# Moving rows of a two-layer decoder trunk begin 8 to 48 bytes further on, sublayer by sublayer

## The edit

The two lists of offsets are changed, and nothing else. The input rows of the first four sublayers begin 32, 16, 48 and 8 bytes further on, those of the fifth where they were, those of the sixth 32 bytes earlier (160 for 192); the fifth's mixed rows share the sixth's room and move with them. The hidden rows of the feed-forward blocks begin 16, 32, 48 and, in the last, 32 bytes further on. The rows stay 1,280 bytes apart and are read in the same order.

```diff
-U_AT = (0, 0, 0, 0, 0, 192)
-HID_AT = (0, 0, 0, 128)
+U_AT = (32, 16, 48, 8, 0, 160)
+HID_AT = (16, 32, 48, 160)
```

## The computation

```python
for i in range(DEPTH):                                    # DEPTH = 2
    g = norm_gains[i]
    y = swiglu(rms_norm(h, g[0]), ffn_w_gate[i, 0], ffn_w_up[i, 0], ffn_w_down[i, 0])
    h = h + 0.5 * rms_norm(y, g[1])
    u = rms_norm(h, g[2])
    y = mixer_ab(u, ...) if i % 2 == 0 else mixer_cd(u, ...)   # projections in and out, heads between
    h = h + rms_norm(y, g[3])
    y = swiglu(rms_norm(h, g[4]), ffn_w_gate[i, 1], ffn_w_up[i, 1], ffn_w_down[i, 1])
    h = h + 0.5 * rms_norm(y, g[5])
return h[:, N_META:]

def swiglu(x, w_gate, w_up, w_down):
    return (jax.nn.silu(x @ w_gate) * (x @ w_up)) @ w_down
```

## Baseline

| | before |
|---|---|
| time, median of 2 runs | 1083.81 us (1083.79 to 1083.83) |
| span of the profiled execution | 1081.8 us |
| PE busy | 1069.1 us (99%) |
| PE weight load busy | 1040.2 us (96%) |
| VectorE busy | 704.9 us (65%) |
| ScalarE busy | 545.2 us (50%) |
| granted TensorE clock | 9 of tenths in all 40 slices (9 is 90% or more) |
| HBM | 165 GB/s over the span |
| chain that ended last | PE 88%, VectorE 6%, ScalarE 2%, DMA 2% |

### One profiled run, no edit

The page is one execution under the profiler, slowest core; times in us unless marked ns, Lnnn a source line. Parts: engine busy times, 40 slices in busy tenths (PEclk is TensorE's granted clock), DMA queues, the critical chain, the costliest instruction groups (busy, mean ns, idle before and its releaser), DMA issues.

```text
span 1081.8 us, 19375 instructions
## 1 busy us (share of the span) xinstructions
PE 1069.1 (99%) x8599; PEld 1040.2 (96%) x8599; DVE 704.9 (65%) x780; ACT 545.2 (50%) x635; POOL 1.6 (0%) x13
## 2 busy tenths in 40 slices
PE   9999999999999999999999999999999999999997
PEld 8999999999999999999999999999999899999986
DVE  6755654488997777665547765564488868766552
ACT  5644443477555765433545634334465766544441
POOL 0000000000000000000000000000000000000000
PEclk9999999999999999999999999999999999999999
DMA  9656556858751445655553655455643344666451
GB/s 316 198 186 189 185 169 165 162 117 193 149 167 45 154 143 172 191 164 176 176 188 119 207 183 182 160 180 181 195 142 117 117 134 161 194 192 212 160 175 40
DMA packets 173072, 180.02 MB, mean 166 GB/s; under 512 B 7508, under 2 KB 165804, under 8 KB 172988
## 3 DMA queue, kind: packets, MB, share of 16 engines
q1 hardware_dynamic: 172668, 177.66, 54.3%
q10 hardware_dynamic: 320, 1.11, 0.3%
HBM read 177.05 MB, written 1.71 MB: 165 GB/s over the span
## 4 chain that ended last, share of the span: by engine, by line
PE 88%; DVE 6%; ACT 2%; DMA 2%; issue 1%; SPq 0%; DVEq 0%; ACTq 0%
PE ps L1819 23%; PE ps L1821 23%; PE ps L1820 23%; PE ps L1925 5%; PE ps L1908 2%; PE ps L1910 2%; PE ps L1909 2%; PE ps L1856 2%; PE ps L1892 1%; PE ps L1853 1%; PE ps L1857 1%; PE ps L2050 1%; DMA a_dram<-dN 1%; DVE w_lo L1195 1%; ACT w_hi L733 1%
## 5 line engine op out<-in xcount | busy, mean ns | idle before, releaser
L1819 PE MATMUL ps<-u,w_hi 128*128 128x272 f32 (+1 forms) x1648 | 472.4, 287 | 1.4 <-DVE w_lo L1195 1.0
L1821 PE MATMUL ps<-u,w_hi 128*128 128x272 f32 (+1 forms) x1648 | 468.5, 284 | 0.0
L1820 PE MATMUL ps<-u,w_lo 128*128 128x272 f32 x1296 | 371.4, 287 | 0.0
L1195 DVE TENSOR_TENSOR w_lo<-raw,w_hi 128x2048 fp32r<-128x2048 f32 (+1 forms) x129 | 285.7, 2237 | 80.2 <-ACT w_hi L733 80.2
L1819 PEld LDWEIGHTS ps<-u,w_hi 128*128 128x128 f32 x1648 | 310.2, 188 | 3.5 <-ACT yT L862 1.2
L1821 PEld LDWEIGHTS ps<-u,w_hi 128*128 128x128 f32 x1648 | 310.2, 188 | 0.0
L733 ACT ACTIVATE w_hi<-raw 128x2048 fp32r<-128x2048 f32 (+1 forms) x129 | 240.2, 1871 | 124.6 <-PE ps L1821 122.9
L1820 PEld LDWEIGHTS ps<-u,w_lo 128*128 128x128 f32 x1296 | 244.1, 188 | 0.3
L1821 PE MATMUL ps<-hid,w_hi 128*128 128x272 f32 x528 | 151.3, 287 | 0.0
L1819 PE MATMUL ps<-hid,w_hi 128*128 128x272 f32 x528 | 151.3, 286 | 0.0
L1820 PE MATMUL ps<-hid,w_lo 128*128 128x272 f32 x528 | 151.3, 286 | 0.0
(11 more groups left out here) (353 smaller groups left out, 1182.4 us busy)
## 6 DMA issues: line engine op xcount, KB each, us to landing
raw<-ffn_w_up SPq DMA_DIRECT2D x33, 1024.0 KB, 5.4
raw<-ffn_w_gate SPq DMA_DIRECT2D x32, 1024.0 KB, 5.4
raw<-ffn_w_down SPq DMA_DIRECT2D x24, 896.0 KB, 5.0
raw<-ab_w_in SPq DMA_DIRECT2D x16, 1024.0 KB, 14.0
raw<-ffn_w_down SPq DMA_DIRECT2D x12, 1024.0 KB, 5.1
raw_far<-ffn_w_gate SPq DMA_DIRECT2D x11, 1024.0 KB, 5.1
raw_far<-ffn_w_up SPq DMA_DIRECT2D x11, 1024.0 KB, 5.3
raw<-cd_w_in SPq DMA_DIRECT2D x9, 1024.0 KB, 5.5
```

The source lines that it names most:

```text
L1195: dve.tensor_tensor(dst, src, w_hi[:, n % NW, 0:rows(n) * CB].bitcast(F32), ALU.subtract)\
L1819: pe.matmul(o, wh, rhs_hi[:, kk, tok], start=first and kk == 0, stop=False)
L1820: pe.matmul(o, wl, rhs_hi[:, kk, tok], start=False, stop=False)
L1821: ins = pe.matmul(o, wh, rhs_lo[:, kk, tok], start=False, stop=last and kk == rows(n) - 1)
```

## Timing with the edit

Change in run time: +1.6%.

The changed kernel took 1101.38 us (median of 2 runs, 1100.9 to 1101.85) against 1083.81 us: a ratio of 1.0162, 95% interval 1.0133 to 1.0192. That is 17.6 us more, within 2%, and slower beyond doubt.

A forecast was written before the change was run, and what follows sets the result against it. The prediction took TensorE, busy for 99% of the span, to bound the kernel wherever the change acts. It added 2 us for the offsets to 1083.8 us, giving 1086 us, range 1064 to 1126 us.

The forecast's parts named there:

- The count of 6,864 matmuls: Matmuls reading moved rows: 4 x 1,056 gate and up, 864 first mixer, 192 second's output, 3 x 528 down projections.
- the outcome within 2%: Whole kernel: time changes by no more than 2% either way; chance 0.55.
- the prediction's own sum: Whole kernel: 1083.8 us before plus 2 us for the shifted row starts, 1086 us.
- the term for the start itself: TensorE's moving reads: pieces of 8 or 16 bytes, one extra at most, 0 to 1.7 ns each, 0 to 10 us.
- The way to a slower kernel: TensorE's moving reads: 64-byte fetches, one more per shifted row, 34 to 68 us, 1118 to 1152 us; slower by over 2%: 0.30.
- The way to a faster kernel: TensorE's matmuls: other starts avoid a present clash, 3 ns each, 21 us, 1063 us; faster by over 2%: 0.15.

## Looking back

### Why the prediction was right within its range and wrong in its main term

**Main cause.**
**What held.** TensorE bounds the kernel wherever the rows are read, and nothing else was to be looked at: its busy time rose by 19.7 us and the span by 18.3, while VectorE and ScalarE, which write the moved rows, kept their times to 0.3 us. The count of 6,864 matmuls that read moved rows left out the 264 of the last down projection, where the moved rows are the stationary operand: they slowed by 4.4 ns each, 1.2 us in all. The time lay in the range of 1064 to 1126 us, and the outcome within 2%, taken as likeliest, came out with 1.6%, but close to its edge. In part that was luck: the prediction's own sum reached 1094 us at most, and what lay above it in the range stood for a mechanism that did not occur.

**The step that failed** is the term for the start itself: "the offsets cost one piece at most: 0 to 1.7 ns", 0 to 10 us, with 2 us put in the sum. It measured 17.6 us, 1.1 to 4.4 ns for each matmul. (6,864 times 1.7 ns is 11.7 us, so the bound of 10 us was also set short of its own working.) The step rested on a reading that could not carry it: in the kernel before every stage of one width runs at the same distance between rows and weights, so its trace says nothing of what another one costs. Absence of a sign in the rows was taken for a small cost.

**The way to a slower kernel** was forecast as one more piece for each shifted row, if TensorE fetched rows in pieces of 64 bytes: 34 to 68 us. The direction came true, the mechanism did not: rows moved by whole 64 bytes, which add no piece, took 1101.6 us, as slow as the change.

**The way to a faster kernel** was the right kind of cause with the wrong sign: "a clash at the present start which other starts avoid". There is such a dependence, and the start of the kernel before was the best of those tried there, with one equal: 123.3 ns against up to 126.7, and 123.3 again with the weights 32 bytes on.

**What the skill says beside this.** The Trainium skill, "TensorE: Matmul & The Clock Gate", section "Step-by-step: what each phase is for", gives TensorE two independent read ports, one for the streaming operand and one for the weights. Two ports there may be, but in these runs the pace depends on where the one read begins relative to the other, so the two reads affect one another. The Trainium skill, "SBUF — State Buffer", section "Specifications (TRN2)", has lines of 16 bytes with a penalty for each crossing; that rule gives no cost for a start moved by 64 bytes, which measured 2.0 ns a matmul, so it does not explain that cost.

**What stays open.** Which distances are good was not mapped for the 272-column stages. The same distance did not always give the same pace: with all rows 32 bytes on and the weights in place, the first and fourth sublayers' gate and up stages ran at 126.6 ns, the third's at 125.3, and a series of matmuls repeated at the end of a run took 125.2 ns for 124.5. The pace can also change within a stage: in that run the fourth's began at 125.3 ns and went on at 126.7 once two matmuls of a norm's sum had come between (at 607.3 us); in the changed kernel the third's, 48 bytes on, began at 123.3 ns and went on at 124.4 behind the same two (at 404.2 us). So the distance does not fix the pace alone; the moment at which a run of matmuls begins, or what went before, takes part, and no run shows which.

### What to carry to other kernels

Where TensorE is busy throughout with matmuls that each load new weights, the place of the moving rows against the weights is a parameter: here it was worth up to 4% of a stage, with no wait in the profile to show it, only in the time from one matmul's start to the next. Before a layout is changed, note that time for each stage, and keep row start less weight start as it was, or try some others on purpose. To tell an alignment cost from a clash between two reads, move both by the same amount: an alignment cost stays, a clash goes away.

### What the runs showed of the hardware that was not expected

- The pace of fp32r matmuls depends on the distance between row start and weight start, and in series of matmuls with the other engines idle it came back after 256 bytes: row 128 bytes on and weights 128 bytes on both gave 125.6 ns, row 64 on and weights 192 on 124.5 and 124.6 ns. One series repeated differed by 0.7 ns, and a return after 128 bytes already is not excluded.
- The sign counts. In the 272-column stages of the feed-forward sublayers a row 32 bytes on against the weights took 125.3 to 126.7 ns, 32 bytes back 123.3, no more than in place.
- At the best distance that ran, 272 columns took 123.3 ns and 256 took 113.3, at a granted clock of 1.00 and with a weight load for each matmul. The Trainium skill, "TensorE: Matmul & The Clock Gate", section "Wait — 56ns, not 53.3ns?", has for back-to-back matmuls columns over 2.4 GHz plus about 2.5 ns, by estimate 115.8 and 109.2 ns; the trace is above both, by 7.5 and 4.1 ns.
- The stationary operand takes part as well: in the last down projection, where the weights are the moving rows, moving the stationary activations by 32 bytes took 233.3 ns for 228.9, and 229.0 with the weights moved by 32 bytes too.
